# A two-phase Strassen feed-forward: products, loads and bank copies in another order

**Profiler page.** One profiled execution on the slowest core, in us unless ns is written; L12 is line 12 of the kernel. 1 busy time (PEld: TensorE's weight loads), 2 busy tenths in 40 slices (PEclk: granted clock), 3 DMA queues, 4 the chain that ended last, 5 costly groups with the idle time before them and its releaser, 6 DMA issues. The chain is left out here.

```text
span 3633.5 us, 42788 instructions
## 1 busy us (share of the span) xinstructions
PE 3430.2 (94%) x16731; PEld 2327.6 (64%) x16731; DVE 2011.3 (55%) x3570; ACT 1273.2 (35%) x2213; POOL 474.0 (13%) x575
## 2 busy tenths in 40 slices
PE   8999899788899999999998999999999997999998
PEld 4666558677678776666666788787784584333333
DVE  3666775756656655766767666566656653000002
ACT  2444333444443323444334455433250521111111
POOL 1112110000000001121110000000010001444443
PEclk9999999899999999999999999999999997999999
DMA  6000461343456562000731444655610215887643
GB/s 226 27 31 21 161 219 70 116 151 128 145 217 215 183 244 80 27 27 24 252 139 64 142 152 150 252 188 186 233 22 3 94 77 207 308 293 255 212 115 116
DMA packets 268148, 524.17 MB, mean 144 GB/s; under 512 B 46160, under 2 KB 115480, under 8 KB 261804
## 3 DMA queue, kind: packets, MB, share of 16 engines
q1 hardware_dynamic: 236572, 397.51, 31.1%
q0 software_dynamic: 29920, 123.28, 10.3%
q10 hardware_dynamic: 1456, 0.66, 0.1%
HBM read 614.13 MB, written 114.82 MB: 201 GB/s over the span
## 5 line engine op out<-in xcount | busy, mean ns | idle before, releaser
L226 PE MATMUL psum<-arena_r,arena_r 128*128 128x512 f32 (+1 forms) x5084 | 1253.0, 400 | 88.6 <-ACT arena_r L2150 41.3
L226 PEld LDWEIGHTS psum<-arena_r,arena_r 128*128 128x128 f32 x5084 | 983.0, 194 | 306.1 <-ACT arena_r L2150 46.8
L226 PE MATMUL psum<-arena 128*128 128x128 f32 (+8 forms) x3834 | 768.2, 377 | 9.8 <-DVE arena L1248 3.8
L226 PEld LDWEIGHTS psum<-arena 128*128 128x128 f32 (+1 forms) x3834 | 471.1, 193 | 263.0 <-issue 195.3
L4307 PE MATMUL psum<-arena 128*64 128x512 f32 x1536 | 341.5, 597 | 6.0 <-DMA arena<-in_expert_w_gate,be_i 5.2
L2269 ACT ACTIVATE arena_r<-arena 128x1024 fp32r<-128x1024 f32 x192 | 193.2, 1051 | 382.6 <-PE psum L226 310.5
L269 POOL TENSOR_SCALAR stat<-stat 128x1 f32<-128x1 f32 (+1 forms) x120 | 38.5, 321 | 2101.5 <-ACT arena L1021 758.2
L2419 DVE TENSOR_TENSOR arena_r<-arena,arena_r 128x1024 fp32r<-128x1024 f32 x192 | 226.2, 1220 | 154.1 <-ACT arena_r L2269 153.4
L234 PEld LDWEIGHTS psum<-const,arena 128*128 128x128 f32 (+1 forms) x1439 | 172.4, 156 | 146.1 <-issue 82.7
L234 PE MATMUL psum<-const,arena 128*128 128x128 f32 (+1 forms) x1439 | 216.1, 290 | 41.4 <-DVE arena L1818 9.0
L4439 DVE TENSOR_TENSOR arena<-arena,psum 128x512 f32<-128x512 f32 x24 | 16.5, 688 | 427.3 <-PE psum L4307 427.3
(11 more groups left out here) (466 smaller groups left out, 3962.0 us busy)
## 6 DMA issues: line engine op xcount, KB each, us to landing
tmp_hidden<-arena SPq DMA_DIRECT2D x224, 256.0 KB, 2.0
arena<-tmp_hidden SPq DMA_DIRECT2D x112, 512.0 KB, 5.4
arena<-in_w_mlp_down SPq DMA_DIRECT2D x96, 512.0 KB, 6.3
arena<-in_w_ada SPq DMA_DIRECT2D x36, 1024.0 KB, 7.5
weight_ring<-in_w_mlp_up SPq DMA_DIRECT2D x32, 1024.0 KB, 5.7
tmp_x_res<-arena SPq DMA_DIRECT2D x32, 512.0 KB, 6.0
arena<-in_w_in SPq DMA_DIRECT2D x6, 2048.0 KB, 16.4
arena<-tmp_x_res SPq DMA_DIRECT2D x24, 512.0 KB, 8.6
```

Source lines behind the costliest of these rows:

```text
L226: i = self.nc.tensor.matmul(out, lhs, rhs, start=start and n == 0, stop=stop and n == len(pairs) - 1, skip_group_check=read_between)
```

**Starting point.**

| what | us or share |
|---|---|
| median of 3 runs (lowest to highest) | 3629.62 (3623.72 to 3632.14) |
| the profiled execution: its time, its span | 3634.78, 3633.5 |
| TensorE busy (matmuls) | 3430.2 (94%) |
| VectorE busy, ScalarE busy | 2011.3 (55%), 1273.2 (35%) |
| mean granted TensorE clock | 0.967 |

**Computes.**

```python
for l in range(DEPTH):                                     # DEPTH = 2
    mod = (cond @ w_ada[l] + b_ada[l])[:, None, :]         # shift, scale, gate for both halves
    ...
    h = rms_norm(x) * (1.0 + scale_a) + shift_a
    x = x + gate_a * hybrid_mixer(h, ...)
    h = rms_norm(x) * (1.0 + scale_f) + shift_f            # x is 1024 x 1024
    x = x + gate_f * (jnp.square(jax.nn.relu(h @ w_mlp_up[l])) @ w_mlp_down[l])   # 1024 -> 4096 -> 1024
```

**Patch.**

- Output stage: products 1 and 2 of chunk 1 are computed there too, product 2 of chunk 0 before the last tile is turned. Their weights come by a load of their own (`sp_up_second`), and the VectorE and ScalarE work at this place is put in another order.
- First phase: the load of modulation unit n + 1 is issued in chunk n, behind the load of weights, where the load of unit n + 1 stood in chunk n + 1 behind the stores of chunk n. TensorE's order of products follows.
- Second phase: ScalarE copies both banks of each pair at all three borders, VectorE works from the copies and takes its four bank steps in three turns; the bank that goes on is now the second of the pair. Turn 1's loads come earlier, and the waits of turn 0 are split.
- End of layer 0: the first tile of the next mixer is stored, loaded, normed and turned within the last stage, and the mixer's loads are reordered.

```diff
@@ pe_output, end
     pe_up(k, l, 0, 1)
+    pe_up(k, l, 0, 2)
     pe_turn_normed(k, l, NT - 1)
-    pe_up(k, l, 0, 2)
+    pe_up(k, l, 1, 1)
+    pe_up(k, l, 1, 2)
@@ dve_output, end
     dve_up_low(k, l, 0, 2)
+    dve_residual(k, l, NT - 1)
     dve_up_low(k, l, 0, 5)
-    dve_residual(k, l, NT - 1)
     dve_high_turned(k, l, NT - 2)
     dve_normed(k, l, NT - 1)
+    dve_up_low(k, l, 1, 1)
     dve_right_sums(k, l, (6,))
+    dve_high_turned(k, l, NT - 1)
+    dve_up_first_sum(k, l, 0)
+    dve_up_low(k, l, 1, 2)
+    dve_right_sums(k, l, (7,))
+    dve_right_low(k, l, 5)
     dve_up_sum(k, l, 0, 3)
+    dve_up_low(k, l, 0, 6)
+    dve_right_low(k, l, 6)
     dve_up_sum(k, l, 0, 7)
-    dve_up_low(k, l, 0, 6)
-    dve_high_turned(k, l, NT - 1)
-    dve_right_sums(k, l, (7,))
-    for p in (5, 6, 3, 7, 4):
+    for p in (3, 7, 4):
         dve_right_low(k, l, p)
-        if p in (3, 7, 4):
-            dve_up_low(k, l, 0, p)
+        dve_up_low(k, l, 0, p)
@@ sp_up_chunks, in chunk n
             sp_up_late(k, l, n - 1)
-        if l + 1 < DEPTH:
-            sp_ada_unit(k, l + 1, n)
+        if l + 1 < DEPTH and n == 0:
+            sp_ada_unit(k, l + 1, 0)
         E.wait_ge(S_.up_act.at("u11", l, n))
         sp_hidden(k, l, "11", n)
         if n + 2 < FFC:
             E.wait_ge(S_.up_dve.at("low", l, n, 4), S_.up_act.at("high", l, n, 4))
             sp_up(k, l, n + 2)
+        if l + 1 < DEPTH and n + 1 < FFC:
+            sp_ada_unit(k, l + 1, n + 1)
         if n == FFC - 1:
             sp_down(k, l, 0)
+            sp_down(k, l, 1)
@@ act_down_copies
         if stage > 0:
-            E.wait_ge(S_.down_dve.at("both", l, stage - 1, i))
-        k.nc.scalar.activation(V.copied[i], k.ps[i], ACT.Copy).then_inc(*S_.down_act.up("copy", l, stage, i))
+            E.wait_ge(bank_added(k, l, stage - 1, i))
+        elif i == 3 and l + 1 < DEPTH:
+            E.wait_ge(S_.ada_dve.at("unit_take", l + 1, FFC - 1))
+        for which, bank in enumerate((kept_bank(k, i), fresh_bank(k, i))):
+            k.nc.scalar.activation(V.copied[which][i], bank, ACT.Copy).then_inc(*S_.down_act.up("copy", l, stage, i, which))
@@ dve_ff, second phase
-        if q % PASS == 0:
-            dve_down_banks(k, l, q // PASS - 1)
-    dve_down_banks(k, l, 3)
+        for i in ((0, 1), (2,), (3,))[q % PASS] if q >= PASS and q % PASS < 3 else ():
+            dve_down_bank(k, l, q // PASS - 1, i)
+    if l + 1 < DEPTH:
+        dve_norm_x(k, l + 1, 0)
+        dve_turned_x(k, l + 1, 0)
+    for i in range(4):
+        dve_down_bank(k, l, 3, i)
@@ pe_down
             if l + 1 < DEPTH:
-                E.wait_ge(S_.ada_dve.at("unit_take", l + 1, FFC - 1))
+                ...
         elif s == 0:
-            E.wait_ge(S_.down_dve.at("both" if stage == 1 else "second", l, stage - 1, i))
+            E.wait_ge(S_.down_act.at("copy", l, stage - 1, i, 1))
...
+        if q == TURNS - 1 and i == 1 and l + 1 < DEPTH:
+            pe_turn_x(k, l + 1, 0)
```

More of the change, by code:

```diff
@@ L909, in pe_mixer @@
     out, made, read = S_.mix_pe, S_.mix_act, S_.mix_dve
-    if l > 0:
-        E.wait_ge(S_.down_dve.at("x", l - 1, NT - 1))
-        pe_turn_x(k, l, 0)
     pe_ga(k, l, 0)
@@ L1182, in dve_mixer @@
     v, out, pe, act, pool = nc.vector, S_.mix_dve, S_.mix_pe, S_.mix_act, S_.mix_pool
-    if l > 0:
-        dve_norm_x(k, l, 0)
-    dve_turned_x(k, l, 0)
     if l == 0:
+        dve_turned_x(k, l, 0)
         dve_first_gains(k)
@@ L1602, in sp_output @@
             sp_keep_x(k, l, t - 2)
+        if t == NT - 1:
+            sp_up_second(k, l)
     sp_keep_x(k, l, NT - 2)
@@ L1766, in act_output @@
     act_up_high(k, l, 0, 6)
+    act_normed_turned(k, l, NT - 2)
     act_normed(k, l, NT - 1)
-    act_normed_turned(k, l, NT - 2)
+    act_up_high(k, l, 1, 1)
+    act_up_copy(k, l, 0, 1)
     act_normed_turned(k, l, NT - 1)
+    act_up_high(k, l, 1, 2)
     for p in (5, 6, 3, 7, 4):
@@ L1869, in dve_output @@
             dve_up_low(k, l, 0, 1)
-        if t in (4, 5):
-            dve_first_low(k, l, t - 4)
+        if t == 4:
+            dve_first_low(k, l, 0)
+            dve_right_sums(k, l, (4,))
         if t == 5:
-            dve_right_sums(k, l, (4, 5))
+            dve_right_sums(k, l, (5,))
+    dve_first_low(k, l, 1)
     k.dve.wait_ge(k.S.out_pe.at("high", l, NT - 1))
@@ L1934, in ff_views @@
     spots = [words(4096 + 512 * n, 512) for n in range(8)] + [words(34816 + 512 * n, 512) for n in range(4)]
-    V.u11, V.u12, V.u22, V.u21 = spots[0:2], spots[2], spots[3], spots[4]
-    V.s1, V.s2, V.s3, V.s4, V.mid = spots[5], spots[6], spots[7], spots[8], spots[9]
+    V.u11, V.u12, V.u22, V.u21 = spots[7:9], spots[2], spots[3], spots[4]
+    V.s1, V.s2, V.s3, V.s4, V.mid = spots[5], spots[6], spots[0], spots[1], spots[9]
+    V.second = shaped(words(4096, 1024), (KC, P))
     V.m1, V.m5 = spots[10:12]
     pair_of = lambda first: shaped(words(first, 1024), (2, 512))
-    V.raw = [[pair_of(first) for first in (26624, 28672, 29696)], [pair_of(first) for first in (32768, 31744, 34816)],
+    V.raw = [[pair_of(first) for first in (26624, 29696, 28672)], [pair_of(first) for first in (32768, 31744, 34816)],
              [pair_of(first) for first in (8192, 10240, 11264, 0)], [pair_of(first) for first in (16384, 14336, 15360, 1024)]]
@@ L1944, in ff_views @@
     V.kept = [shaped(ring[:, at(n, 1024)], (2, 512)) for n in (2, 3, 4, 5, 0, 1, 6, 7)]
-    V.copied = [words(24576 + 512 * n, 512) for n in range(4)]
+    V.copied = [[words(24576 + 512 * n, 512) for n in range(4)], [words(first, 512) for first in (18432, 18944, 19456, 37888)]]
     V.sum = [words(36864 + 512 * n, 512) for n in range(2)]
@@ L1969, in ff_arrived, with up_arrived, up_weight, sp_up_second @@
     return (k.S.ff_in0, k.S.ff_in1, k.S.ff_in2, k.S.ff_in3)[slot]
-def up_arrived(k, l, n):
-    return ff_arrived(k, up_slot(n)).at("up", l, n)
-def up_weight(k, n, j, i):
+def up_arrived(k, l, n, p=0):
+    return ff_arrived(k, 1).at("second", l) if n == 1 and p in (1, 2) else ff_arrived(k, up_slot(n)).at("up", l, n)
+def up_weight(k, n, p):
+    j, i = {1: (0, 0), 2: (1, 0), 3: (0, 1), 4: (1, 1)}[p]
+    if n == 1 and p in (1, 2):
+        return k.ff.second[:, at(j, 4), :]
     return k.ff.wide[up_slot(n)][:, at(j, 4), at(i)]
+def sp_up_second(k, l):
+    k.sp.wait_ge(x_stored(k, 4).at("kept", l), k.S.out_dve.at("xn", l, 4))
+    wu = k.d["w_mlp_up"][l].rearrange("(k p) n -> p k n", p=P)
+    k.nc.sync.dma_start(k.ff.second, wu[:, :, 256:256 + P]).then_inc(*ff_arrived(k, 1).dma("second", l))
 def hidden_stored(k, kind):
@@ L2053, in raw_free @@
     if q == 0:
-        E.wait_ge(S_.up_pe.at(l, FFC - 1, 2))
-        if part == 1:
-            E.wait_ge(S_.up_pe.at(l, FFC - 1, 6))
+        E.wait_ge(S_.up_pe.at(l, FFC - 1, 6 if part == 1 else 2))
+    elif q == 1:
+        E.wait_ge(S_.up_pe.at(l, FFC - 1, (3, 4, 6, 6)[part]))
     elif q < 3 or (part > 1 and q == 3):
@@ L2110, in sp_ff @@
     sp_up_chunks(k, l)
-    for q in range(1, TURNS):
+    for q in range(2, TURNS):
         sp_down(k, l, q)
@@ L2115, in sp_ff @@
                 sp_back_x(k, l, t)
[L2116 to L2122, removed]
+        if l + 1 < DEPTH:
+            if q == 3 * PASS - 4:
+                sp_mixer_o(k, l + 1)
+            if q == 3 * PASS + 2:
+                sp_mixer_am(k, l + 1)
+            if q == 3 * PASS + 4:
+                sp_mixer_qk(k, l + 1)
+            if q == TURNS - 3:
+                E.wait_ge(S_.down_dve.at("x", l, 3))
+                sp_store_x(k, l, 0)
+            if q == TURNS - 2:
+                sp_first_x(k, l + 1)
     if l + 1 < DEPTH:
-        sp_first_x(k, l + 1)
-        sp_mixer_o(k, l + 1)
         sp_mixer_v(k, l + 1)
-        E.wait_ge(S_.down_pe.at(l, TURNS - 3, 3))
+        for t in range(1, 4):
+            sp_store_x(k, l, t)
+        E.wait_ge(S_.down_pe.at(l, TURNS - 1, 3))
         k.nc.sync.dma_start(k.mix.wkv_up, k.d["w_kv_up"][l + 1]).then_inc(*S_.kv_up_in.dma(l + 1))
-        E.wait_ge(S_.down_pe.at(l, TURNS - 1, 3))
         sp_up_weights(k, l + 1)
     else:
+        for t in range(4):
+            sp_store_x(k, l, t)
         sp_second_ahead(k)
@@ L2144, in act_up_high @@
     if p in (1, 2, 4):
-        E.wait_ge(up_arrived(k, l, n))
-        src = up_weight(k, n, *{1: (0, 0), 2: (1, 0), 4: (1, 1)}[p])
+        E.wait_ge(up_arrived(k, l, n, p))
+        src = up_weight(k, n, p)
     else:
@@ L2200, in act_up_copy, with kept_bank, fresh_bank @@
     k.nc.scalar.activation(V.m1 if p == 1 else V.m5, up_bank(k, n, 0 if p == 1 else 2), ACT.Copy).then_inc(*S_.up_act.up("copy", l, n, p))
+def kept_bank(k, i):
+    return k.ps[4 + i]
+def fresh_bank(k, i):
+    return k.ps[i]
 def act_down_copies(k, l, stage):
@@ L2216, in act_ff @@
         more = n + 1 < FFC
-        act_up_copy(k, l, n, 1)
         if n > 0:
+            act_up_copy(k, l, n, 1)
             act_up_last(k, l, n - 1)
             act_up_high(k, l, n, 4)
-        if more:
+        if n > 0 and more:
```

(82 more changed lines are left out.)

**Estimate beforehand.** The prediction took TensorE to bound the feed-forward. Its terms of 58, 10, 8 and 3 us sum to 79 us, so 3629.6 - 79 = 3551 us, with a range of 3530 to 3588 us.

**Effect.** The edit saved 3.0% of the run time.

| | before | after |
|---|---|---|
| median us (lowest to highest), runs taken together | 3627.15 (3623.72 to 3632.14) | 3517.97 (3516.78 to 3519.42) |
| the profiled execution: time, span | 3634.78, 3633.5 | 3516.78, 3515.5 |
| ratio of times, 95% interval | | 0.9698 (0.9681 to 0.9715) |

The change saves 109.2 us by the medians. The profiled execution of before was 7.6 us above its median, so the two traces stand 118.0 us apart.

The account below looks back on a forecast made before the run.

Parts of the forecast that it names:

- That VectorE stays late: Slower case: each chunk keeps its stop of about 3 us, reordered starts and borders add time: 3652 us; chance of slower 0.03.
- I take 58 of the 64 us: Layer 0's first phase: with w_ada loaded earlier nearly all TensorE stops go, saving 58 of about 64 us lost there.
- of the 14.7 us behind the low parts I take 8: TensorE's waits behind the low parts (L2419), mostly near stage borders and the end: 8 of 14.7 us saved.
- the start of the feed-forwards, 10 us forecast: Start of both feed-forwards: products 1 and 2 of chunk 1 fill gaps such as the 13.0 us of waits; 10 us saved.
- The mixer's first tile, 3 us forecast: Before the mixer's first tile: 3 of the 3.7 us that TensorE waits there are saved.

**Why the prediction was too cautious.**

The direction and the main cause were right: 3551 us in a range of 3530 to 3588 us were forecast, and 3517.97 us were measured. The gain was 109.2 us where 79 were forecast, so the time fell below the range. The 79 us were a sum of four terms: 58 us for the load of the modulation weights, 10 us for the starts of the two feed-forwards, 8 us for the low parts in the second phase, and 3 us for the mixer's first tile. The first term was too small by 13 to 17 us, and the other three together, 21 us, by 16: with the load put back and all else changed, the kernel still gained 37.4 us (29 to 41 by the 95% interval).

**The main cause is the load of the modulation weights.** In the kernel before, VectorE met the modulation unit of a chunk, a small side computation for the next layer, some 4.7 us before its load of `w_ada` had landed. It stood there 15 times, 70.8 us in all, in layer 0's first phase, and behind the unit stood the sum that the seventh product waits for. (The profile books these stops of TensorE on a ScalarE rounding, which itself had waited for VectorE behind the unit and in chunk 1 ended 0.06 us after that sum.) Moving the load alone, in the kernel before, gave 71.2 us; putting it back alone, in the changed kernel, cost 74.6 us. So about two thirds of the 109.2 us are this one reordering in the queue of loads. The unit's own 3.06 us a chunk stayed on VectorE and cost nothing, since the sum was then ready some 2 us ahead. That VectorE stays late, the way in which the time could have been slower, did not happen in the chunks.

The Trainium skill, PSUM — Partial Sum Buffer, section "Engine vs sequencer instructions", states that the queues of ScalarE, VectorE and GpSimd are strictly first in, first out. The trace agrees: VectorE idles 4.84 us at the unit, and runs the sum only behind it.

**The step that failed first: "I take 58 of the 64 us".** The reordering was worth 71 to 75 us, and between the same products the stretch became 72.1 us shorter. The 64 us, the forecast's loss of the stretch, came from layer 1's pace of 0.232 us a matmul, read from a window of 312.5 us of which TensorE was idle for 4.6 us; it was not a pace without gaps. The changed kernel ran the stretch in 289.4 us for 1269 recorded matmuls, 0.228 us each; at that pace the forecast's own count of 1267 would have taken 289 us, and the loss would have read 70 us. The further 6 us were held back on no row at all. That the stops are only part of the loss, the forecast had right: of the 72.1 us 44.0 were idle time and 28.0 the lower clock, 0.92 on average where the changed kernel has 1.00. After each stop of 2.6 to 3.9 us the next 12 matmuls took 4.3 to 5.5 us instead of 2.9. Some 2 us of the 72.1 are not the load's: the stop in front of the second phase fell from 2.62 to 0.45 us, and with the load moved alone it stayed at 2.62 us.

The Trainium skill, TensorE: Matmul & The Clock Gate, section "HAM oscillation — how this bites in real kernels", describes this pattern, where a wait for a load between groups of matmuls lets each group begin at the lower clock. The trace agrees, with its 0.92.

**The step that failed by most: "of the 14.7 us behind the low parts I take 8".** The low parts are the remainders that VectorE forms for each turn of the second phase. That phase became 15.2 us shorter in layer 0 and 8.4 us in layer 1, 23.6 us in all, of which 15.0 us were idle time and the other 8.6 us shorter matmuls at a higher clock. The term took half of one row of waits. Of that row 13.4 us went, and with it a stop of 2.2 us for a ScalarE rounding in layer 1. The clock was left out: before, in layer 0, it fell to 0.85, 0.83 and 0.83 in the three windows of 20 us that hold or follow a stop. The largest single piece was shown: with VectorE's four bank steps (which add out the PSUM banks of a stage) put back into one turn at each border, the kernel took 16.3 us more, and stops of TensorE of 2.7 and 1.9 us behind stages 1 and 2 (counted from 0) came back in both layers. Four steps of 3.2 us stood in front of the low parts of the next turn; spread over three turns they stand behind the low parts. The rest of the 23.6 us was not taken apart by an experiment, nor was what the new ScalarE copies are worth by themselves.

**The term that was half of what came: the start of the feed-forwards, 10 us forecast.** It was 7.4 us in layer 0 and 12.2 us in layer 1, 19.6 us by the traces. Two more kernels bear this out: with the load moved alone, so with the old starts, the two stretches took 48.8 and 48.7 us, and with the load put back, so with the new starts, 41.2 and 37.5 us, which is 18.8 us less. The forecast priced one row, the 13.0 us of waits for the first sum. TensorE stood idle for 31.4 us in these two stretches: 9.4 us more for the low part of the right operand, and 9.0 us for the last normed tile, in front of which the change puts product 2 of chunk 0. After, 18.3 us of idle time are left, and the granted clock rose from 0.79 and 0.76 to 0.88 and 0.91, worth 6.5 us. The forecast was right that VectorE's row of work still ends in a stop, now of 6.8 us in layer 0 and 3.7 us in layer 1, ahead of product 7 of chunk 0. Which of the moves at this place brought how much was not tried.

**The mixer's first tile, 3 us forecast:** no gain can be seen. Of the 3.7 us that it was priced from, only 2.8 us lay in front of this tile; the rest lay at the start of the run. From the last product to the mixer's next transpositions it took 30.8 us with the early tile and 30.5 us with the tile put back. The next step waits for the last rows of x to be stored, and the early tile moved the stops in front of that step into one stop of 7.6 us. Here the forecast took a wait for the path without asking which wait ends last. The whole time with the tile put back was 3521.17 us, which can't be told from 3517.97 us.

**What to carry to other kernels.**

Where an engine works in program order, look for a wait for a load in front of work that the bottleneck needs, and issue that load as soon as its buffer is free; the engine that the profile names as releaser may be another than the one held up. Price a stop of TensorE by its length and by the slower matmuls behind it, from a stretch of the same kernel that has no stops, and count all the idle time of the stretch that a change touches, not one row of its waits. Long side work at a stage border belongs behind the operands of the next turn, spread over several turns.

**What the runs showed of the hardware.**

A stop of the same length did not always cost clock. Behind stage 1 (counted from 0) of the second phase the kernel before stopped 3.37 us in both layers; the 20 us around the stop had a granted clock of 0.83 in layer 0, while 20 us around it in layer 1 had 1.00. With the bank steps in one turn a stop of 2.75 us in layer 0 left it at 1.00. The three windows, in this order:

```profile
1228.91:1248.91 20.00, 16.63 (x63) 13.18 (x62) 18.03 (x20) 5.87 (x6) 0.00 (x0) 0.83 0.51 189
2485.00:2505.00 20.00, 16.63 (x73) 13.45 (x73) 18.63 (x21) 6.50 (x7) 0.00 (x0) 1.00 0.55 200
1149.00:1169.00 20.00, 17.25 (x77) 13.97 (x76) 16.60 (x18) 5.41 (x6) 0.00 (x0) 1.00 0.47 170
```

In the first phase of layer 0 of the kernel before, with a stop of 2.6 to 3.9 us in every 24 us, the product behind each of them ran slow (12 matmuls in 4.3 to 5.5 us instead of 2.9). Why one stop lowers the clock and another does not was left open.
